# Gate products of a gated recurrence: two fp32 matmuls in place of six split ones, and an eighth weight slot

### What is the reference?

```python
def rg_lru(x, w_a, b_a, w_x, b_x, lam):          # x: the convolved branch, 512 x 1024
    xb = x.reshape(bsz, t, 8, 128)
    r = sigmoid(einsum("btnd,nde->btne", xb, w_a) + b_a)     # gate product 1
    i = sigmoid(einsum("btnd,nde->btne", xb, w_x) + b_x)     # gate product 2
    log_a = -8 * r * softplus(-lam)
    a = exp(log_a)
    u = sqrt(-expm1(2 * log_a)) * i * xb
    return scan(h = a * h + u)

for l in range(DEPTH):
    h = rmsnorm(x, norm_pre_mix[l])
    xa, ga, q, fz, vi, og, gate_a, gate_b = split(h @ w_in[l])
    xa = causal_dwconv(xa, conv_a_w, conv_a_b)
    ya = rg_lru(xa, ...) * gelu(ga)
    yb = norm(hgrn2(q, fz, vi, ...)) * silu(og)
    mix = sigmoid(gate_a) * (ya @ w_branch_a) + sigmoid(gate_b) * (yb @ w_branch_b)
    x = x + rmsnorm(mix @ w_out)
    up = causal_dwconv(rmsnorm(x) @ w_up, conv_f_w, conv_f_b)
    x = x + rmsnorm((gelu(up[gate]) * up[val]) @ w_down)
```

### Which lines change?

The gate products take the raw fp32 block weights and the unsplit convolved x: two matmuls for each head in place of six. The splits of both (a copy on ScalarE and a subtraction on VectorE for each) fall away with their semaphores. The gates wait for the last step of the convolution, the loaded block weights and `o_ln` of the head before. The space of one split copy of the block weights and of the split x goes to an eighth raw slot; the slot that joined late in that space is given up, so the final number of slots is 16 as before.

```diff
-RING = 7
+RING = 8
...
-R_V, R_PART0, R_PART0_TOO, R_PART1, R_PART1_TOO, R_H, R_H_TOO, R_LRU, R_LRU_TOO = range(RING, RING + 9)
+R_V, R_PART0, R_PART0_TOO, R_PART1, R_PART1_TOO, R_H, R_H_TOO, R_LRU = range(RING, RING + 8)
...
-        lru_hi = new("lru_hi", [P, HEADS, 2, P], F32R)
-        lru_lo = new("lru_lo", [P, HEADS, 2, P], F32R)
+        lru_w = new("lru_w", [P, HEADS, 2, P])
...
-        xc_hi = new("xc_hi", [P, T], F32R)
-        xc_lo = new("xc_lo", [P, T], F32R)
...
-            pool.wait_ge(g_spread, 1)
...
-                    pool.wait_ge(xc_lo_ready, j - 1)
+                    pool.wait_ge(gates_done, 2 * j - 2)
...
-            act.wait_ge(lru_landed, 16)
-            A(lru_hi[:, :, :, :], lru_w[:, :, :, :], ACT.Copy).then_inc(lru_hi_ready, 1)
...
-                act.wait_ge(conv_step, LRU_TAPS * (j + 1))
-                if j:
-                    act.wait_ge(gates_done, 2 * j)
-                A(xc_hi[:, :], xc[j % 2][:, :], ACT.Copy).then_inc(xc_hi_ready, 1)
...
-            dve.wait_ge(lru_hi_ready, 1)
-            V.tensor_tensor(lru_lo[:, :, :, :], lru_w[:, :, :, :], lru_hi[:, :, :, :].bitcast(F32), ALU.subtract)\
-                .then_inc(lru_lo_ready, 1)
...
-            def xc_split(j):
-                dve.wait_ge(xc_hi_ready, j + 1)
-                V.tensor_tensor(xc_lo[:, :], xc[j % 2][:, :], xc_hi[:, :].bitcast(F32), ALU.subtract)\
-                    .then_inc(xc_lo_ready, 1)
...
             def gate(j):
-                pe.wait_ge(xc_lo_ready, j + 1)
-                pe.wait_ge(lru_lo_ready, 1)
-                if j >= 2:
-                    pe.wait_ge(o_ln, j - 1)
+                pe.wait_ge(conv_step, LRU_TAPS * (j + 1))
+                pe.wait_ge(lru_landed, 16)
+                if j:
+                    pe.wait_ge(o_ln, j)
                 for g, b, read in ((0, B_R, r_ready), (1, B_I, i_ready)):
                     if j:
                         pe.wait_ge(read, j)
-                    hi, lo = lru_hi[:, j, g, :], lru_lo[:, j, g, :]
-                    MM(bank[b][:, :], hi, xc_hi[:, :], start=True, stop=False)
-                    MM(bank[b][:, :], hi, xc_lo[:, :], start=False, stop=False)
-                    MM(bank[b][:, :], lo, xc_hi[:, :], start=False, stop=True).then_inc(gates_done, 1)
+                    MM(bank[b][:, :], lru_w[:, j, g, :], xc[j % 2][:, :], start=True, stop=True).then_inc(gates_done, 1)
```

More of the change, by code:

```diff
@@ L97 @@
 GELU_S = 0.7978845608028654
-R_V, R_PART0, R_PART0_TOO, R_PART1, R_PART1_TOO, R_H, R_H_TOO, R_LRU, R_LRU_TOO = range(RING, RING + 9)
-MORE_RING = RING + 9
+R_V, R_PART0, R_PART0_TOO, R_PART1, R_PART1_TOO, R_H, R_H_TOO, R_LRU = range(RING, RING + 8)
+MORE_RING = RING + 8
 JOIN = {R_V: "v1b", R_PART0: f"P{HEADS - 2}", R_PART0_TOO: f"P{HEADS - 2}", R_PART1: f"P{HEADS - 1}",
-        R_PART1_TOO: f"P{HEADS - 1}", R_H: f"P{HEADS - 1}", R_H_TOO: f"P{HEADS - 1}", R_LRU: "za1a", R_LRU_TOO: "za1a"}
+        R_PART1_TOO: f"P{HEADS - 1}", R_H: f"P{HEADS - 1}", R_H_TOO: f"P{HEADS - 1}", R_LRU: "za1a"}
 def free_after(n):
@@ L263, in layer @@
         kd_tm = new("kd_tm", [P, NT, P])
-        off_xc = top[0]
         xc = [new(f"xc{s}", [P, T]) for s in range(2)]
-        xc_hi = new("xc_hi", [P, T], F32R)
-        xc_lo = new("xc_lo", [P, T], F32R)
         xx = new("xx", [P, M])
@@ L281, in layer @@
         l_h = l_2
-        lru_w = at("lru_w", [P, HEADS, 2, P], F32, off_l)
-        early, _ = over(off_xc)
+        early, _ = over(off_l)
         g_row = early("g_row", [1, D])
@@ L303, in layer @@
             w_raw.append(at(f"w_raw{R_H + s}", [P, WT], F32, off_h + WT * 4 * (2 + s)))
-        for s in range(2):
-            w_raw.append(at(f"w_raw{R_LRU + s}", [P, WT], F32, off_lru + WT * 4 * s))
+        w_raw.append(at(f"w_raw{R_LRU}", [P, WT], F32, off_lru))
         bank = [ctx.enter_context(nc.psum_tensor(f"bank{b}", [P, T], F32)) for b in range(8)]
@@ L332, in layer @@
         setup_a = sem("setup_a")
-        lru_hi_ready = sem("lru_hi_ready")
-        lru_lo_ready = sem("lru_lo_ready")
         fold_made = sem("fold_made")
@@ L374, in layer @@
         conv_step = sem("conv_step")
-        xc_hi_ready = sem("xc_hi_ready")
-        xc_lo_ready = sem("xc_lo_ready")
         gates_done = sem("gates_done")
@@ L475, in tile @@
                     sp.wait_ge(tile_done, LAST_P + 1)
-                elif slot in (R_LRU, R_LRU_TOO):
+                elif slot == R_LRU:
                     sp.wait_ge(gates_done, 2 * HEADS)
@@ L682, in o_out @@
                 act.wait_ge(o_done, j + 1)
-                if j == 0:
-                    act.wait_ge(lru_lo_ready, 1)
-                    act.wait_ge(lru_hi_ready, 1)
                 A(o_f[:, j, :], o_p, ACT.Copy).then_inc(o_read, 1)
@@ L1026, in recur @@
                 dve.wait_ge(ga_ready, 1)
-                if j == 0:
-                    dve.wait_ge(lru_lo_ready, 1)
                 V.scalar_tensor_tensor(out=ya[:, j, :], in0=ga_fm[:, j, :], scalar=0.5, in1=l_h[:, PRE:T],
@@ L1086, in _ @@
                 conv(j)
-                xc_split(j)
                 if j:
```

### What does the profiler show before the change?

The page is one execution under the profiler, slowest core; times in us unless marked ns, Lnnn a source line. Parts: engine busy times, 40 slices in busy tenths (PEclk is TensorE's granted clock), DMA queues, the critical chain, the costliest instruction groups (busy, mean ns, idle before and its releaser), DMA issues.

```text
span 373.1 us, 6324 instructions; the slowest of 8 cores (369.0 to 373.1 us)
## 1 busy us (share of the span) xinstructions
PE 364.1 (98%) x2573; PEld 221.4 (59%) x2573; DVE 175.6 (47%) x370; ACT 148.3 (40%) x256; POOL 43.4 (12%) x79
## 2 busy tenths in 40 slices
PE   7999999999999999999999999999999999999993
PEld 4988557467585787886585867653445334345320
DVE  0665823406859575146348476645413044325501
ACT  3462811137474651274465544662012232223301
POOL 1001003006041220014031130310000000000000
PEclk9999999999999999999999999999999999999999
DMA  7999799193453523062663619656999999999991
GB/s 221 317 285 314 274 295 324 57 320 133 150 189 114 226 91 135 0 231 93 252 231 114 225 47 325 250 209 142 332 342 292 347 330 343 343 338 344 322 354 41
DMA packets 14053, 86.67 MB, mean 232 GB/s; under 512 B 1719, under 2 KB 2759, under 8 KB 4040
## 3 DMA queue, kind: packets, MB, share of 16 engines
q1 hardware_dynamic: 13474, 86.00, 68.5%
q10 hardware_dynamic: 550, 0.27, 0.3%
HBM read 85.73 MB, written 0.26 MB: 230 GB/s over the span
## 4 chain that ended last, share of the span: by engine, by line
PE 89%; DMA 8%; POOL 0%; ACT 0%; DVE 0%; issue 0%; POOLq 0%
PE bank L1245 24%; PE bank L1255 13%; PE bank L1323 9%; DMA w_raw<-weights_dram 8%; PE bank L1327 8%; PE bank L1324 8%; PE bank L1213 4%; PE bank L1230 4%; PE bank L1235 4%; PE bank L1231 4%; PE bank L1388 2%; PE bank L1365 1%; PE bank L1367 1%; PE bank L1366 1%; PE bank L1219 1%; PE bank L1375 1%
## 5 line engine op out<-in xcount | busy, mean ns | idle before, releaser
L1323 PE MATMUL bank<-h_hi,w_hi 128*128 128x512 f32 x128 | 52.1, 407 | 0.0
L1324 PE MATMUL bank<-h_lo,w_hi 128*128 128x512 f32 x128 | 50.4, 394 | 0.0
L1245 PE MATMUL bank<-w_raw,h_own 128*64 128x512 f32 x160 | 36.5, 598 | 0.0
L1245 PE MATMUL bank<-w_raw,g_f 128*64 128x512 f32 x160 | 36.5, 598 | 0.0
L871 DVE TENSOR_TENSOR w_lo<-w_raw,w_hi 128x2048 fp32r<-128x2048 f32 x12 | 27.3, 2284 | 10.9 <-ACT w_hi L592 10.9
L1327 PE MATMUL bank<-h_hi,w_lo 128*128 128x512 f32 x128 | 32.4, 395 | 0.0
L1323 PEld LDWEIGHTS bank<-h_hi,w_hi 128*128 128x128 f32 x128 | 24.1, 188 | 8.1 <-issue 2.9
L974 DVE TENSOR_SCALAR f_t<-k_t,hc 128x512 f32<-128x512 f32 x8 | 3.9, 486 | 52.9 <-ACT k_t L742 52.9
L565 POOL TENSOR_TENSOR k_t<-k_t,f_t 128x445 f32<-128x445 f32 x8 | 8.3, 1038 | 165.6 <-DVE f_t L979 165.6
L1327 PEld LDWEIGHTS bank<-h_hi,w_lo 128*128 128x128 f32 x128 | 24.1, 188 | 5.7
L1324 PEld LDWEIGHTS bank<-h_lo,w_hi 128*128 128x128 f32 x128 | 24.1, 188 | 4.9
(11 more groups left out here) (220 smaller groups left out, 552.2 us busy)
## 6 DMA issues: line engine op xcount, KB each, us to landing
w_raw<-weights_dram SPq DMA_DIRECT2D x77, 1024.0 KB, 13.8
x_in<-x_dram SPq DMA_DIRECT2D x4, 512.0 KB, 11.0
lru_w<-lru_w_dram SPq DMA_DIRECT2D x1, 1024.0 KB, 22.4
v_own<-v_tm ACTq DMA_DIRECT2D x2, 132.0 KB
valid<-there_dram SPq DMA_DIRECT2D x1, 256.0 KB, 23.6
x_own<-x_dram SPq DMA_DIRECT2D x2, 128.0 KB, 2.6
g_post<-gains_dram SPq DMA_DIRECT2D x2, 128.0 KB, 3.0
g_pref<-gains_dram SPq DMA_DIRECT2D x2, 128.0 KB, 3.1
```

Of the source, the lines that this page charges most:

```text
L1245: ins = MM(acc[OWN * c:OWN * c + OWN, :], x[:, k0 + k, HALO:M], w_raw[RAW_SLOT[tiles[c]]][:, HALF * k:HALF * k + HALF], start=first and k ...
L1323: MM(psum, part_of(w_hi, k), h_hi[:, k, :], start=k == 0, stop=False)
L1324: MM(psum, part_of(w_hi, k), h_lo[:, k, :], start=False, stop=False)
```

### How long did it take before?

| | |
|---|---|
| time, median of 3 runs | 375.57 us (374.67 to 375.85) |
| profiled execution, its own time | 374.86 us |
| its span, slowest core (all cores) | 373.1 us (369.0 to 373.1) |
| granted TensorE clock, by core | 0.991 to 0.999 |
| TensorE busy | 364.1 us, 98% |
| VectorE, ScalarE, GpSimd busy | 175.6, 148.3, 43.4 us |
| chain that ended last: TensorE, DMA | 89%, 8% |
| read from HBM | 85.73 MB, 230 GB/s over the span |

### What did the forecast say?

TensorE's own length was taken to set the pace through the gates, then the DMA stream of up and down tiles to the end. Longer gate matmuls add 3.0 us: 375.6 + 3.0 = 378.6 us, range 377.1 to 379.7.

### Faster or slower?

New time over old: 1.0059, so slower.

| | before | after |
|---|---|---|
| time, median of 6 runs each | 375.36 us (374.67 to 375.85) | 377.39 us (376.75 to 378.41) |
| ratio after / before | | 1.0059, 95% interval 1.0039 to 1.0079 |
| profiled execution, its own time | 374.86 us | 377.66 us |
| its span, slowest core (all cores) | 373.1 us (369.0 to 373.1) | 375.9 us (370.4 to 375.9) |
| TensorE busy, slowest core | 364.1 us | 366.8 us |

The change made the kernel slower by 0.59%: 0.0059 x 375.36 = 2.2 us, with 1.5 to 3.0 us inside the interval. VectorE lost 8.2 us of work and ScalarE 6.8, and nothing of it came back at the end. The ratios here and in the experiments are of fast executions alone, since some executions of the same kernels ran with cores at a lower granted clock and took about 4% longer or more.

What follows compares the result with a forecast made beforehand.

Steps and rivals of the forecast that it cites:

- TensorE is the pace, the removed splits are off the path: Between 93 and 246 us: TensorE busy all the time at full clock, VectorE 91 and ScalarE 80 of 153 us.
- The eighth slot brings nothing: Between 93 and 246 us no TensorE wait for weights to end; between 246 and 261 no tile brought forward.
- The price of the gates: On TensorE, per head: two fp32 matmuls at 0.895 us, 1.79 us, against 1.40 to 1.50; 0.3 to 0.4 us more.
- a switch from one kind of matmul to the other: In head 0's gates, 84.22 to 85.72: included in the 1.50 us of six split matmuls, 1.40 us without it.
- the sum took 3.0: Whole kernel: 375.6 + 3.0 = 378.6 us, from 2.3 to 3.1 us added over eight heads.
- The delay passes to the end unshortened: After the last head's output: held queue starts later, 33 tiles stream, 31.48 us of DMA close the chain; full delay kept.
- Hidden waits that a lighter VectorE would shorten, the way to a faster kernel: In TensorE's heads: with the eighth slot, about 0.5 us per head, 4 us against 3 added, 374.3 us; faster 0.05.

### Why was the prediction right on the direction and a little high on the size?

Forecast: 378.6 us, from 377.1 to 379.7, slower. Measured: 377.39 us, 0.59% slower (0.39 to 0.79).

**The main cause.** Each head's two gate products, as two full fp32 matmuls of 128x128 by 512 columns, keep TensorE for 1.71 us, against 1.40 us for six fp32r matmuls (1.82 against 1.50 at three of the heads). Over eight heads that lengthens TensorE's way to the last head's output (counted from its first product over own tokens) from 205.03 to 207.46 us, by 2.43 us, and on the slowest cores TensorE has no idle time there. With nothing but these matmuls exchanged in the kernel before, the ratio was 1.0056 and the way 207.46 us; with the whole change but short matmuls the ratio was 0.9994.

Below, the way is TensorE's, from its first product over own tokens to the last head's output product, read on each core.

**TensorE is the pace, the removed splits are off the path: right.** VectorE and ScalarE lost 8.2 and 6.8 us of work. With the gate matmuls short again and the splits still gone the kernel had the ratio 0.9994 to before (0.9976 to 1.0012), so at most 0.24% or 0.9 us can hide there, and the way was 0.2 us shorter, most of it in the gate matmuls themselves.

**The eighth slot brings nothing: right.** With 7 slots the changed kernel had the ratio 1.0061 and the same 207.46 us. The DMA queue waited a little more for slots (144.1 in place of 142.4 us for those that VectorE's splits free), in a stretch where DMA works at 0.48, and TensorE didn't wait for it.

**The price of the gates: the mis-sized term.** The forecast priced an fp32 matmul at 0.895 us, a quarter of a row of products over own tokens: 16 instructions in eight pairs, the two of a pair half as wide as the array and side by side, in 3.58 us. A full-width one takes 1.71 / 2 = 0.855 us. That is the time of 4 x 512 columns at 2.4 GHz, 2048 / 2400 = 0.853 us, almost without a gap. The Trainium skill, "FP8 and Floating Point Precision", section "TensorE Precision Notes", says that true fp32 takes four passes through the array; the trace agrees, with 0.855 us.

The halves of a pair do overlap fully, as the forecast assumed, and the width is not what made the price too high. In the kernel before, on all cores, the pairs inside such a row start 0.429 to 0.430 us apart, which is the step of one full-width fp32 instruction, 0.429 us in the gates. The 3.58 us hold two things more: the first step is 0.05 us longer, and the last one 0.10 us where quarter-width products (128*32) follow. The same 16 instructions take 3.48 us where another product follows, as these rows of the slowest core show (175.31 - 171.83 and 182.14 - 178.56):

```profile
171.83 3.65 PE L1245 MATMUL bank<-w_raw,h_own 128*64 128x512 f32 x16
175.31 1.19 PE L1388 MATMUL bank<-v_tm,kd_tm 128*64 128x128 f32 x16
...
178.56 3.65 PE L1245 MATMUL bank<-w_raw,h_own 128*64 128x512 f32 x16
182.14 1.93 PE L1255 MATMUL bank<-w_raw,h_own 128*32 128x256 f32 x32
```

So the trace of before held the right price, 4 x 0.429 = 1.72 us for the gates of a head, and with it 2.5 us for eight. The forecast also named a switch from one kind of matmul to the other in the 1.50 us of head 0; fp32 gates pay the same 0.10 us there, so it drops out of the difference.

The forecast gave 2.3 to 3.1 us over eight heads, and measured were 2.43 on the way (2.5 by the gates' own distances); but the sum took 3.0, near the upper end, with no row that spoke for it. That is 0.6 us of the 1.2 us by which the time was high; 0.2 more is the level of before, 375.6 in the forecast and 375.36 measured with it; the rest is within the interval of the added time, 1.5 to 3.0 us.

**The delay passes to the end unshortened: right, by a reason told too narrowly.** The forecast let the stream of up and down tiles carry the delay, since the queue waits for the last head's output. It does: the queue went on 3.0 us later on the slowest core. But TensorE carries it as well. On some cores the 72 instructions of the last down products run without a wait, 15.62 us in one piece, and there TensorE closes the chain. Both begin at the same event, so both move together: with the gate matmuls made twice the way grew by 13.84 us, and the stretch behind it was 119.7 us in the mean of the cores, against 119.2 with the change and 119.5 before.

**Hidden waits that a lighter VectorE would shorten, the way to a faster kernel: not there.** A busy row of TensorE with modelled ends could have hidden them. They don't: with the same fp32 gate matmuls TensorE's way to the last head's output was 207.45 to 207.46 us both with all splits and without them (one core of the changed kernel at 208.01).

### What carries over to other kernels?

Splitting an fp32 product in three fp32r matmuls costs 3 x 0.23 us against 0.855 us for full fp32 here, at 512 columns and full width; where TensorE is the pace, the split is worth keeping even if it costs other engines 15 us, as long as those have room. Price a matmul by the distance of starts inside a row, not by a row's length over its count: the first and the last step of a row can be longer, here by 0.05 and 0.10 us. When cores start at different times, compare ways between two marks on each core, not the spans of the slowest: here seven of eight cores agreed within 0.05 us, where the interval of the runs is 0.75 us to either side.

### What did the runs show of the hardware?

The cores of one execution don't start alike. Two matmuls of 512 columns early on (a gain row spread over 128 partitions, four instructions) took 1.98 us on core 6 before and 3.78 us on core 6 after:

```profile
5.70 1.98 PE L1219 MATMUL bank<-g_row,ones_row 1*128 1x512 f32 x4
```

```profile
6.05 3.78 PE L1187 MATMUL bank<-g_row,ones_row 1*128 1x512 f32 x4
```

That is about the length at 2.4 and at 1.2 GHz of the same work: the 1.98 us is also what the gates' four instructions took at a granted clock of 1.00. The profile's clock column shows 1.00 for both at 4 to 8 us, but it does so wherever no clock was recorded, and on core 6 after the records start only at 15.3 us, against 5.3 us on core 6 before. On core 4 it was the other way round, 3.78 before and 1.98 after, so it isn't the change. The Trainium skill, "TensorE: Matmul & The Clock Gate", section "What's actually happening", says that the default state is throttled and that the point of release varies from run to run; these rows agree, with 1.98 and 3.78 us. Over the 48 cores of the six profiles, the 21 with 3.78 us have their first clock record at 13.9 to 15.4 us and reach the first product over own tokens at 42.3 to 42.9 us; the 27 others, with 1.98 to 2.4 us, have it at 5.2 to 6.9 us and get there at 38.5 to 40.1. In each of the six profiles the slowest core was one of the late ones, and one to five cores were late. So some 3 us of the measured time are set before the first head, and they are larger than the change.

The second point: two half-width fp32 matmuls side by side take no longer than one full-width one. The pairs of instructions start 0.429 us apart, and so do the single instructions of a full-width fp32 matmul of 512 columns; in both cases a matmul is two such steps.

The third: the first gate matmul took 0.10 us more after transposes or quarter-width products than after full-width ones, as fp32 (0.53 against 0.43 us an instruction) and as fp32r (0.34 against 0.23). Which property of the work ahead brings it, no run here separates.
